# Hybrid decoder layer on 8 cores: the residual's first half placed over the last input weight, the x chunks and the squares, and fetched when the projections end

## The chip, the cores and the metric

The kernel runs on the 8 cores of one Trainium2 chip, one launch, no exchange between cores: each core takes one of 4 sequences and every second block of 128 of its query rows. The metric is the device time in microseconds of the slowest core. Engines are called PE (TensorE), ACT (ScalarE), DVE (VectorE), POOL (GpSimd) and SP (SyncE, which here only issues transfers).

## What is computed

```python
def reference(x, ...):                     # x: (4, 4096, 1024) float32
    h = rmsnorm(x, norm_mix_g)
    q, k, v, lru_u, lru_g = jnp.split(h @ w_in, ...)         # 5 x 512 columns
    attn_out = diff_attention(q, k, v, lam, subln_g, ...)    # 4 heads, two softmax maps, ALiBi, causal
    u = causal_depthwise_conv(lru_u, conv_w, conv_b)
    lru_out = rg_lru(u, ...) * gelu(lru_g)                   # recurrence over the sequence
    x = x + concat(attn_out, lru_out) @ w_out
    x = x + square(relu(rmsnorm(x) @ w_up)) @ w_down         # 1024 -> 4096 -> 1024
    return rmsnorm(x, final_g)
```

## The kernel before

**Stages.** A core projects all 4096 tokens of its sequence in 8 chunks of 512 (X0 and X1 hold them in turn, in bf16; WIN0 to WIN4 hold the five input weights k, v, q, u, g). Chunk by chunk it writes K and V, the own queries (in AM), and the recurrence's input. The recurrence works in float32 arrays RI, W, UC, UB and GB: gates (`tz`, `ae` on ACT), `W` and `bx` on POOL, one table-heavy pair `sg` on ACT (a square root of W and a gelu of GB), four scans `sc` on DVE, and `mx` on POOL, which writes the product to LM. Attention is cut into 544 units of two key blocks: `S` (scores, PE), `ex` (exponential to one of 6 PT buffers, ACT), `PV` (values, PE). There are 3 score banks. The 2048 own tokens then go through the output projection and the MLP in two halves f = 0 and 1, each in two parts tt of 512 tokens: `wo` (8 groups of 8 matmuls per tt), `up` and `dn` (4 rounds of 16 groups each). The MLP of f = 0 is worked while attention still runs, as filling between units.

**A wo group.** A group takes one of 3 PSUM banks F0 to F2, has a half "a" and a half "b" of 4 matmuls of 512 columns, and gives its bank back when DVE's `woe` (L1161) has added it to the residual in X10 (f = 0) or over K (f = 1). So a fourth group can't begin before the first `woe`, and `woe` needs the residual there: SP's `xr` (L1441) fetches it from xo, 2 MB per tt. POOL's `hm` (L1364) then scales it to HM0, ACT's `sx` (L915) squares it to SQX.

**Memory.** The arrays of the projections (sA) and those of the MLP (sB) share addresses. In sB the order is WS0, WS1, R, D4M, HM0, X10, SQX, RBM. X10 lies over the recurrence's arrays there, so `xr` for f = 0 waits until `mx`, the last carry and the last `ucb` are done. WS0 and WS1 (the MLP's weights, fetched and cast to bf16 by POOL's queue, L1369, two 1 MB pieces a set) lie over WIN0 to WIN3.

**Order.** `make_plan` runs a small event model: each item has an engine, a duration, a priority and the items it comes after; of the items that are ready the engine takes the one of lowest priority number. The order so found is written out as each engine's static program, and semaphore waits are put in by hand in the functions of `build_program` (`residual`, `gained`, `sp_program`). Where the model sees PE idle for over 0.8 us, `fill` puts dummy matmuls (L664) ahead of the item, to keep the clock up. The model's times decide the order alone.

Of the kernel before, what the change touches and what calls it, by code (L numbers as in the profile page):

```python
# [202 lines left out]
def make_plan():  # L203
    P = Plan()
# [135 lines left out]
    def slices(S):  # L340
        return [("wsd2", S, 0), ("wsd2", S, 1)]

    for f in range(2):
        for tt in range(2):
            P.add("SP", ("xr", f, tt), 0.1, 0, lru_done if f == 0 else [("S", NU - 1), ("PV", NU - 1)])
            P.add("DQ", ("xrd", f, tt), 7.5, 40.5 + 9 * f, [("xr", f, tt)])
            ps = [4 * f + 2 * tt, 4 * f + 2 * tt + 1]
            mixed = [("te", 4 * p + h) for p in ps for h in range(4)] + [("mx", p) for p in ps]
            for n in range(8):
                g = ("wo", f, tt, n)  # L350
                group(g, 1.727, 200 + 100 * f, slices(9 * f) + mixed)
                P.add("DVE", ("woe", f, tt, n), 0.61, 0, [fin(g), ("xrd", f, tt)], give=g)
                P.add("POOL", ("hm", f, tt, n), 0.85, 1, [("woe", f, tt, n)])
        for k in range(4):
            Su, Sd = 9 * f + 1 + 2 * k, 9 * f + 2 + 2 * k
            for tt in range(2):
                for n in range(8):
                    g = ("up", f, k, tt, n)
                    q = ((f * 4 + k) * 2 + tt) * 8 + n
                    qo = q - NR  # L360
                    old = [("upa", qo // 64, qo // 16 % 4, qo // 8 % 2, qo % 8)] if qo >= 0 else []
                    group(g, 1.727, 200 + 100 * f + 10 * (2 * k + 1) + tt, slices(Su) +
                          [("hm", f, tt, c8) for c8 in range(8)] + [fin(("mbc", f, 0, tt))])
                    P.add("DVE", ("upr", f, k, tt, n), 0.69, 0, [fin(g), ("mrb", f, 0, tt)] + old, give=g)
                    war = [("wo", f, tt, x) for x in range(8)] if k == 0 else [("dn", f, k - 1, tt, x)
                                                                              for x in range(8)]
                    P.add("ACT", ("upa", f, k, tt, n), 0.54, 1, [("upr", f, k, tt, n)] + [fin(x) for x in war])
                for n in range(8):
                    g = ("dn", f, k, tt, n)
                    group(g, 1.727, 200 + 100 * f + 10 * (2 * k + 2) + tt, slices(Sd) +  # L370
                          [("upa", f, k, tt, x) for x in range(8)])
                    P.add("DVE", ("dne", f, k, tt, n), 0.61, 0, [fin(g), ("hm", f, tt, n), ("sx", f, 0, tt, n // 4)],
                          give=g)
        for w in range(2):
            for tt in range(2):
                q = norm_seq(f, w, tt)
                for hh in range(2):
                    src = [("woe", f, tt, 4 * hh + x) if w == 0 else ("dne", f, 3, tt, 4 * hh + x) for x in range(4)]
                    old = [("F", ("mst",) + NORMS[q - 1], "ab"[hh])] if q else lru_done
                    P.add("ACT", ("sx", f, w, tt, hh), 1.8, 1.1, src + old)  # L380
                group(("mst", f, w, tt), 0.82, 2, [("sx", f, w, tt, 0)], [("sx", f, w, tt, 1)])
                P.add("DVE", ("mms", f, w, tt), 0.2, 0.1, [fin(("mst", f, w, tt))], give=("mst", f, w, tt))
                P.add("POOL", ("mpw", f, w, tt), 1.0, 0, [("mms", f, w, tt)])
                P.add("DVE", ("md4", f, w, tt), 0.7, 0.1, [("mpw", f, w, tt)] +
                      ([fin(("mbc",) + NORMS[q - 1])] if q else []))
                group(("mbc", f, w, tt), 0.88, 2, [("md4", f, w, tt)])
                old = ([("upr", f, 3, tt, x) for x in range(8)] if w else
                       ([("y", 0, tt, x) for x in range(8)] if f else []))
                P.add("ACT", ("mrb", f, w, tt), 0.52, 0, [fin(("mbc", f, w, tt))] + old, give=("mbc", f, w, tt))
        for tt in range(2):  # L390
            for n in range(8):
                P.add("DVE", ("y", f, tt, n), 0.67, 0.6, [("mrb", f, 1, tt), ("sx", f, 1, tt, n // 4)])
            for hh in range(2):
                P.add("SP", ("yd", f, tt, hh), 0.1, 0, [("y", f, tt, 4 * hh + x) for x in range(4)])
                P.add("DQ", ("ydd", f, tt, hh), 5.0, 0, [("yd", f, tt, hh)])
# [32 lines left out]
def build_program(debug=False):  # L428
# [21 lines left out]
    with ExitStack() as es:  # L450
# [44 lines left out]
        with ExitStack() as sA:  # L495
            WIN = [sb(f"WIN{g}", [128, 8, 512], BF, sA) for g in range(5)]
            X = [sb(f"X{i}", [128, 8, 512], BF, sA) for i in range(2)]
            RI = sb("RI", [128, 8, 512], F32, sA)
            W = sb("W", [128, 4, 512], F32, sA)
            UC = [sb(f"UC{i}", [128, 512], F32, sA) for i in range(2)]  # L500
            UB = [sb(f"UB{i}", [128, 516], F32, sA) for i in range(2)]
            GB = sb("GB", [128, 4, 256], F32, sA)
            SQ = sb("SQ", [128, 4, 512], BF, sA)
            RB = [sb(f"RB{i}", [128, 512], F32, sA) for i in range(2)]
            UCB = [sb(f"UCB{i}", [128, 512], BF, sA) for i in range(2)]
            wgate_b = sb("wgate_b", [128, 8, 128], BF, sA)
            D4 = sb("D4", [128, 4, 128], F32, sA)

        with ExitStack() as sB:
            WS = [sb(f"WS{i}", [128, 8, 1024], BF, sB) for i in range(2)]  # L510
            R = [sb(f"R{i}", [128, 512], F32, sB) for i in range(NR)]
            D4M = sb("D4M", [128, 4, 128], F32, sB)
            HM0 = sb("HM0", [128, 2, 8, 512], BF, sB)
            X10 = sb("X10", [128, 2, 8, 512], F32, sB)
            SQX = sb("SQX", [128, 8, 512], BF, sB)
            RBM = [sb(f"RBM{i}", [128, 512], F32, sB) for i in range(2)]
        RT, IT = RI[:, 0:4, :], RI[:, 4:8, :]
# [744 lines left out]
        def pool_program(e):  # L1262
# [97 lines left out]
            def gained(f, tt, n):  # L1360
                w.wait_ge(s_woe, count["woe", f, tt, n])
                if f:
                    w.wait_ge(s_pv, NU)
                e.tensor_scalar(out=HM[f][:, tt, n, :], in0=X1[f][:, tt, n, :], scalar1=pcol(PC_GMLP + n), scalar2=1.0,  # L1364
                                op0=ALU.mult, op1=ALU.mult).then_inc(s_hm, 1)

# [46 lines left out]
        def sp_program(e):  # L1413
            w = Lane(e)
            for key in order["SP"]:
                kind, a = key[0], key[1:]
                if kind == "wst":
                    g, q = a
                    if g in (WQ, WU):
                        c = int(g == WU)  # L1420
                        chunk_half(w, c, 0)
                        chunk_half(w, c, 1)
                        w.wait_ge(s_sq, count["sq", c, 1])
                    elif g == WG:
                        casts_done(w, WK)
                    e.dma_start(out=stages[g][:, 4 * q:4 * q + 4, :],
                                in_=win[g][:, 4 * q:4 * q + 4, :]).then_inc(d_wst[g][q], 16)
                elif kind == "xs":
                    c, q = a
                    e.dma_start(out=x_stages[c][:, 4 * q:4 * q + 4, :],  # L1430
                                in_=xb[c][:, 4 * q:4 * q + 4, :]).then_inc(d_xs[c][q], 16)
                elif kind == "xr":
                    f, tt = a
                    if f == 0:
                        w.wait_ge(s_mx, total["POOL", "mx"])
                        w.wait_ge(s_car, total["DVE", "car"])
                        w.wait_ge(s_ucb, total["POOL", "ucb"])
                    else:
                        w.wait_ge(s_s, NU)
                        w.wait_ge(s_pv, NU)  # L1440
                    e.dma_start(out=X1[f][:, tt], in_=xo[f, tt]).then_inc(d_xr[2 * f + tt], 16)  # L1441
                elif kind == "yd":
                    f, tt, hh = a
                    w.wait_ge(s_y, upto([("y", f, tt, 4 * hh + x) for x in range(4)]))
                    e.dma_start(out=yT[f, tt][:, 4 * hh:4 * hh + 4, :],
                                in_=X1[f][:, tt, 4 * hh:4 * hh + 4, :]).then_inc(d_y, 16)
            w.wait_ge(d_y, 16 * total["SP", "yd"])
# [121 lines left out]
```

## Time and profile before

| | |
|---|---|
| median of 3 runs | 1129.1 us (1128.66 to 1222.91) |
| the profiled execution | 1126.27 us |
| its span, slowest core (7) | 1125.2 us |
| spans of the 8 cores | 1118.2 to 1125.2 us |
| PE busy | 1077.7 us, 96% |
| ACT busy | 622.7 us, 55% |
| DVE busy | 598.4 us, 53% |
| POOL busy | 273.7 us, 24% |
| DMA traffic, mean | 69 GB/s |
| share of the 16 DMA engines' span | 22.2% POOL's queue, 8.1% SP's |

A row of the timeline gives the start, the length, engine, line, operation and tiles, a count where equal instructions are merged, and in brackets the idle time before it with what ended it. Matmuls overlap, so the distance between two starts and not the length of one tells the pace. PEclk is the granted clock of PE: 1.00 is the upper of its two levels (2.4 GHz), 0.50 the lower one (1.2 GHz).

### The profile page before, as it was taken

How to read it: one execution, taken by the hardware profiler on the slowest of the kernel's cores; microseconds unless marked ns; L12 is line 12 of the kernel's file. 1: busy time of each engine (PE TensorE's matmuls, PEld its weight loads, DVE VectorE, ACT ScalarE, POOL GpSimd, SP SyncE). 2: the span in 40 equal slices, each digit the busy share in tenths (PEclk: the TensorE clock that was granted, in tenths of full speed). 3: DMA queues.
4: the chain of work that ended last, by engine and by line, in shares of the span. 5: the costliest groups of instructions: out<-in, count | busy, mean ns of one | idle time of the engine just before them, and what ended most of it. 6: DMA issues, size and time to landing. Idle time of an engine off the chain costs nothing.

```text
span 1125.2 us, 25573 instructions; the slowest of 8 cores (1118.2 to 1125.2 us)
## 1 busy us (share of the span) xinstructions
PE 1077.7 (96%) x9178; PEld 666.7 (59%) x9178; DVE 598.4 (53%) x1147; ACT 622.7 (55%) x924; POOL 273.7 (24%) x358
## 2 busy tenths in 40 slices
PE   9988989899999999998999999999999999999995
PEld 7555557577768576867777744444444544444443
DVE  3587868777767556664332343344347343333435
ACT  4558488898999889799889703030322311121221
POOL 2444354554444334234220000000005100000000
PEclk9999899999999999998999999999999999999998
DMA  9820020220110200444003084444448444444403
GB/s 279 266 39 2 8 32 6 35 39 2 15 25 3 39 2 1 77 77 150 3 10 69 11 216 75 75 75 75 75 75 225 75 76 76 75 75 75 75 1 150
DMA packets 11066, 77.69 MB, mean 69 GB/s; under 512 B 1216, under 2 KB 1216, under 8 KB 3008
## 3 DMA queue, kind: packets, MB, share of 16 engines
q0 software_dynamic: 7056, 44.31, 22.2%
q1 hardware_dynamic: 3744, 31.46, 8.1%
q8 instruction: 77, 1.26, 0.5%
q14 instruction: 45, 0.37, 0.1%
q10 hardware_dynamic: 144, 0.29, 0.1%
HBM read 111.97 MB, written 8.39 MB: 107 GB/s over the span
## 4 chain that ended last, share of the span: by engine, by line
PE 75%; DVE 10%; DMA 6%; issue 5%; ACT 2%; POOL 1%; DVEq 0%; SPq 0%; POOLq 0%; ACTq 0%
PE F L658 51%; PE O L801 9%; PE S L780 8%; DVE UC L1067 3%; PE F L725 2%; DMA V<-win 2%; DMA X<-xb 2%; DMA K<-win 2%; PE F L651 1%; DVE OC L1119 1%; PE F L731 1%; DVE UB L1057 1%; DVE JK L1133 1%; PE F L699 1%; DVE K L1203 1%
## 5 line engine op out<-in xcount | busy, mean ns | idle before, releaser
L900 ACT ACTIVATE PT<-S,CST 128x512 bf16<-128x512 f32 x512 | 325.5, 696 | 44.5 <-PE S L780 40.7
L801 PE MATMUL O<-V,PT 128*128 128x129 bf16 x2176 | 213.1, 222 | 8.3 <-ACT PT L900 5.5
L780 PE MATMUL S<-QP,K 128*128 128x128 bf16 x2176 | 210.9, 221 | 0.9 <-ACT PT L900 0.4
L801 PEld LDWEIGHTS O<-V,PT 128*128 128x128 bf16 x2176 | 153.4, 99 | 54.2 <-issue 20.4
L1171 DVE SCALAR_TENSOR_TENSOR R<-F,RBM 128x512 f32<-128x512 f32 x128 | 88.3, 691 | 148.3 <-PE F L658 148.0
L936 ACT ACTIVATE AM<-R 128x512 bf16<-128x512 f32 x64 | 40.2, 629 | 226.3 <-DVE R L1171 226.3
L780 PEld LDWEIGHTS S<-QP,K 128*128 128x128 bf16 x2176 | 147.1, 99 | 16.0 <-issue 5.7
L658 PE MATMUL F<-AM,WS 128*128 128x512 bf16 x640 | 154.1, 379 | 1.7 <-DVE X L1179 1.2
L658 PE MATMUL F<-LM,WS 128*128 128x512 bf16 x640 | 154.4, 379 | 0.0
L658 PE MATMUL F<-X,WIN 128*128 128x512 bf16 x512 | 130.9, 386 | 3.9 <-DVE K L1022 2.1
L658 PE MATMUL F<-HM,WS 128*128 128x512 bf16 x512 | 115.6, 379 | 0.0
L658 PE MATMUL F<-V,WS 128*128 128x512 bf16 x512 | 112.5, 379 | 0.0
L658 PEld LDWEIGHTS F<-AM,WS 128*128 128x128 bf16 x640 | 60.9, 98 | 73.7 <-issue 6.7
L658 PEld LDWEIGHTS F<-LM,WS 128*128 128x128 bf16 x640 | 61.8, 98 | 71.7 <-issue 1.1
L1369 POOL DMA_DIRECT2D WS<-wml x36 | 19.8, 551 | 342.1 <-PE F L658 342.0
L1067 DVE SCALAR_TENSOR_TENSOR UC<-UB,CST,UC 128x512 f32<-128x512 f32 x96 | 80.2, 835 | 17.1 <-POOL UC L1315 9.7
L658 PEld LDWEIGHTS F<-V,WS 128*128 128x128 bf16 x512 | 50.1, 98 | 60.5 <-issue 0.6
L658 PEld LDWEIGHTS F<-HM,WS 128*128 128x128 bf16 x512 | 49.0, 98 | 54.1
L936 ACT ACTIVATE LM<-R 128x512 bf16<-128x512 f32 x64 | 40.2, 629 | 69.6 <-DVE R L1171 69.6
L1179 DVE TENSOR_TENSOR X<-F,X 128x512 f32<-128x512 f32 x64 | 44.2, 691 | 60.6 <-PE F L658 56.5
L1179 DVE TENSOR_TENSOR K<-F,K 128x512 f32<-128x512 f32 x64 | 44.2, 691 | 60.0 <-PE F L658 57.1
L658 PEld LDWEIGHTS F<-X,WIN 128*128 128x128 bf16 x512 | 46.6, 99 | 46.3 <-issue 10.4
(124 smaller groups left out, 1259.0 us busy)
## 6 DMA issues: line engine op xcount, KB each, us to landing
WS<-wml POOLq DMA_DIRECT2D x36, 1024.0 KB, 14.0
X<-xb POOLq DMA_DIRECT2D x12, 512.0 KB, 8.0
K<-win SPq DMA_DIRECT2D x4, 1024.0 KB, 18.9
X<-xo SPq DMA_DIRECT2D x2, 2048.0 KB, 13.0
K<-xo SPq DMA_DIRECT2D x2, 2048.0 KB, 14.7
yT<-X SPq DMA_DIRECT2D x4, 1024.0 KB, 6.7
yT<-K SPq DMA_DIRECT2D x4, 1024.0 KB, 3.9
RI<-xb SPq DMA_DIRECT2D x2, 1024.0 KB, 9.9
```

What stands on the lines that cost most here:

```text
L651: ins = e.matmul(B[:, s:s + 1], lhsT=src[:, c0 + c, s * 128:(s + 1) * 128], rhs=ones_bf[:, 0:1], start=(half == "a" and s == 0 and c == 0) ...
L658: ins = e.matmul(B, lhsT=lhs(c), rhs=rhs(c), start=(c == 0), stop=(c == 7))
L699: ins = e.matmul(B[:], lhsT=ones_f[:], rhs=D4M[:].rearrange("p s t -> p (s t)"), start=True, stop=True)
L725: ins = e.matmul(B[:, y * 256:(y + 1) * 256], lhsT=WIN[wi][:, j, b0:b0 + 128], rhs=own(XC[:, j, :]), start=(j == 0), stop=(j == 7))
L780: ins = e.matmul(B[:, c0:c0 + 128], lhsT=kT, rhs=Qp[:, q0:q0 + 128], start=(x == 0 and m == 0), stop=(x == 1 and m == 1 and not is_diag(n)))
L801: ins = e.matmul(O[:, m, o0:o0 + 129], lhsT=Pt[:, p0:p0 + 128], rhs=V[:, kb, h, :], start=(u == 0 and x == 0), stop=(x == 1 and is_diag(n)))
L900: ins = e.activation(out=Pt[:], in_=B[:], func=AF.Exp, bias=BT[:, col:col + 1], scale=0.125)
L936: e.activation(out=act_place(f, n, tt), in_=R[q % NR][:], func=AF.Square).then_inc(s_upa, 1)
L1067: ins = e.scalar_tensor_tensor(out=o[:], in0=u[:, 1 + k:513 + k], scalar=pcol(PC_CW + cg * 4 + k), in1=o[:], op0=ALU.mult, op1=ALU.add)
L1171: e.scalar_tensor_tensor(out=R[q % NR][:], in0=F[bank["up", f, k, tt, n]][:], scalar=0.0, in1=RBM[tt][:], op0=ALU.max, op1=ALU.mult).then_ ...
L1179: e.tensor_tensor(out=X1[f][:, tt, n, :], in0=F[bank["dn", f, k, tt, n]][:], in1=X1[f][:, tt, n, :], op=ALU.add).then_inc(s_dne, 1)
L1369: e.dma_start(out=WS[Sx % 2][:, 4 * part:4 * part + 4, :], in_=wml[Sx % 9][:, 4 * part:4 * part + 4, :]).then_inc(d_ws[Sx % 2], 16)
```

## The change

X10 moves in sB from behind HM0 to right behind WS0 and WS1, and HM0 behind it. In sA, SQ and RB move up to stand behind X0 and X1. X10's first half (tt = 0) then lies over WIN4 and X0, its second over X1, SQ and RB; HM0 lies over RI. So `xr` for f = 0 waits for the last matmul groups that read the chunks 6 and 7 and for the last squares, and for tt = 1 also for the last readers of RB, and no longer for the recurrence; instead `hm` waits for the recurrence's end. The plan gets the same rules.

```diff
+    chunk7 = [fin(g) for g in groups_of(7)]
+    x10_free = [[fin(g) for g in groups_of(6)] + chunk7,
+                chunk7 + [fin(("st", 7))] + [("kev", 7, h) for h in range(4)] + [("uev", 7, cg) for cg in range(4)] +
+                [("qev", 7, i) for i in range(2)] + [("gev", 7, i) for i in range(2)]]
...
-            P.add("SP", ("xr", f, tt), 0.1, 0, lru_done if f == 0 else [("S", NU - 1), ("PV", NU - 1)])
+            P.add("SP", ("xr", f, tt), 0.1, 0, x10_free[tt] if f == 0 else [("S", NU - 1), ("PV", NU - 1)])
...
-                P.add("POOL", ("hm", f, tt, n), 0.85, 1, [("woe", f, tt, n)])
+                P.add("POOL", ("hm", f, tt, n), 0.85, 1, [("woe", f, tt, n)] + (lru_done if f == 0 else []))
...
             WS = [sb(f"WS{i}", [128, 8, 1024], BF, sB) for i in range(2)]
+            X10 = sb("X10", [128, 2, 8, 512], F32, sB)
+            HM0 = sb("HM0", [128, 2, 8, 512], BF, sB)
             R = [sb(f"R{i}", [128, 512], F32, sB) for i in range(NR)]
             D4M = sb("D4M", [128, 4, 128], F32, sB)
-            HM0 = sb("HM0", [128, 2, 8, 512], BF, sB)
-            X10 = sb("X10", [128, 2, 8, 512], F32, sB)
...
+                else:
+                    w.wait_ge(s_mx, total["POOL", "mx"])
+                    w.wait_ge(s_car, total["DVE", "car"])
                 e.tensor_scalar(out=HM[f][:, tt, n, :], in0=X1[f][:, tt, n, :], scalar1=pcol(PC_GMLP + n), scalar2=1.0,
...
                     if f == 0:
-                        w.wait_ge(s_mx, total["POOL", "mx"])
-                        w.wait_ge(s_car, total["DVE", "car"])
-                        w.wait_ge(s_ucb, total["POOL", "ucb"])
+                        w.wait_ge(s_f, f_upto(groups_of(6) + groups_of(7) + [("st", 7)]))
+                        w.wait_ge(s_sq, total["ACT", "sq"])
+                        if tt:
+                            rb_unread(w, 6)
+                            rb_unread(w, 7)
+                            w.wait_ge(s_rb, total["ACT", "rb"])
```

The plan's order changes from the fourth `wo` group on. On PE, right behind the second half of the third `wo` group, there stood before (F is a bank of a group, S a score bank, O the value banks):

```order
L658 MATMUL F1<-LM,WS0 128x512 x4
L801 MATMUL O<-V,PT3 128x129 x4
L780 MATMUL S0<-QP2,K 128x128 x4
L780 MATMUL S1<-QP2,K 128x128 x4
L801 MATMUL O<-V,PT4 128x129 x4
L801 MATMUL O<-V,PT5 128x129 x4
L780 MATMUL S2<-QP2,K 128x128 x4
```

With the change there stand in the same place:

```order
L663 MATMUL F1<-LM,WS0 128x512 x4
L669 MATMUL F2<-ones_bf 128x128 x20
L663 MATMUL F2<-AM,WS0 128x512 x4
L663 MATMUL F0<-AM,WS0 128x512 x4
L663 MATMUL F2<-LM,WS0 128x512 x4
L663 MATMUL F0<-LM,WS0 128x512 x4
L663 MATMUL F1<-AM,WS0 128x512 x4
L806 MATMUL O<-V,PT3 128x129 x4
L785 MATMUL S0<-QP2,K 128x128 x4
```

Before, 34 units of attention stood in a row until the fourth `wo` group; now 20 dummy matmuls and five halves of the groups four to six come first, and from there on a half stands between every three units. On DVE, behind the last head of the pass before (L1155), there stood before the four scans, the carry, a head's queries and its end, and then the first residual sums:

```order
L1155 TENSOR_SCALAR AM<-F1,CST 128x256
L1090 SCALAR_TENSOR_TENSOR RI<-RI,CAR 128x512 x4
L1095 COPY CAR<-RI 128x4
L1104 COPY QP2<-AM 64x256
L1105 COPY QP2<-AM 64x256
L1117 RECIPROCAL RL<-O 128x4
```

With the change:

```order
L1160 TENSOR_SCALAR AM<-F1,CST 128x256
L1166 TENSOR_TENSOR X10<-F2,X10 128x512
L1166 TENSOR_TENSOR X10<-F0,X10 128x512
L1166 TENSOR_TENSOR X10<-F1,X10 128x512
L1166 TENSOR_TENSOR X10<-F2,X10 128x512
L1166 TENSOR_TENSOR X10<-F0,X10 128x512
L1095 SCALAR_TENSOR_TENSOR RI<-RI,CAR 128x512
L1166 TENSOR_TENSOR X10<-F1,X10 128x512
L1095 SCALAR_TENSOR_TENSOR RI<-RI,CAR 128x512 x3
L1166 TENSOR_TENSOR X10<-F2,X10 128x512
L1100 COPY CAR<-RI 128x4
```

Five residual sums now stand ahead of the first scan, a sixth ahead of the other three.

## Rows read from the trace of the kernel before

**Rows 1.** The page: span, and busy time of the engines.

```profile
span 1125.2 us, 25573 instructions; the slowest of 8 cores (1118.2 to 1125.2 us)
...
PE 1077.7 (96%) x9178; PEld 666.7 (59%) x9178; DVE 598.4 (53%) x1147; ACT 622.7 (55%) x924; POOL 273.7 (24%) x358
```

**Rows 2.** Busy times by stretch: stretch, length, engines; then PEclk, DMA share, GB/s.

```profile
504.70:531.70 27.00, 20.70 (x277) 18.38 (x277) 12.45 (x22) 25.84 (x41) 10.51 (x8) 0.87 0.37 126
531.70:586.00 54.30, 54.21 (x667) 40.62 (x665) 17.13 (x46) 45.66 (x71) 12.13 (x18) 1.00 0.04 17
```

**Rows 3.** Groups of PE instructions from 504.6 to 531.69.

```profile
L780 PE MATMUL S<-QP,K 128*128 128x128 bf16 x136 | 13.3, 235 | 0.6 <-ACT PT L900 0.4
L801 PE MATMUL O<-V,PT 128*128 128x129 bf16 x136 | 13.3, 237 | 5.7 <-ACT PT L900 5.5 <-DVE OC L1123 0.2
```

**Rows 4.** PE's timeline: last projection, pace at full clock, the pause.

```profile
490.00 1.04 PE L725 MATMUL F<-X,WIN 128*128 128x256 bf16 x8
...
491.10 0.39 PE L780 MATMUL S<-QP,K 128*128 128x128 bf16 x4
491.32 0.39 PE L801 MATMUL O<-V,PT 128*128 128x129 bf16 x4
...
501.93 1.02 PE L658 MATMUL F<-AM,WS 128*128 128x512 bf16 x4
502.79 0.39 PE L801 MATMUL O<-V,PT 128*128 128x129 bf16 x4
...
503.69 1.03 PE L658 MATMUL F<-LM,WS 128*128 128x512 bf16 x4
510.19 0.59 PE L801 MATMUL O<-V,PT 128*128 128x129 bf16 x4 [5.48 <-ACT PT L900]
```

**Rows 5.** ACT's timeline around the last square root and gelu.

```profile
502.40 1.28 ACT L883 ACT_TABLE_LOAD   x1
...
509.36 1.84 ACT L900 ACTIVATE PT<-S,CST 128x512 bf16<-128x512 f32 x3
```

**Rows 6.** Two stretches behind 504.7, columns as in rows 2.

```profile
504.70:510.20 5.50, 0.02 (x2) 0.04 (x2) 0.57 (x1) 5.45 (x6) 2.01 (x2) 0.85 0.00 0
510.20:515.00 4.80, 4.80 (x46) 4.80 (x47) 4.80 (x3) 3.73 (x7) 4.76 (x3) 0.50 0.00 0
```

**Rows 7.** DVE's timeline: the four scans, and the first residual sums.

```profile
509.63 7.59 DVE L1090 TENSOR_TENSOR_SCAN RI<-RI,CAR 128x512 f32<-128x512 f32 x4 [7.84 <-POOL RI L1341]
...
530.14 1.89 DVE L1161 TENSOR_TENSOR X<-F,X 128x512 f32<-128x512 f32 x3 [3.73 <-DMA X<-xo]
```

**Rows 8.** SP: issue of the residual's two parts, their landing on core 7, then core 0.

```profile
519.89 2.81 SPq L1441 DMA_DIRECT2D X<-xo  x2
...
DMA to landing us min/median/max: 10.2/13.0/15.8
...
DMA to landing us min/median/max: 7.8/10.8/13.8
```

**Rows 9.** POOL's timeline: set 1 of the weights, its landing; the last mix.

```profile
488.03 1.18 POOL L1369 DMA_DIRECT2D WS<-wml  x2 [0.52 <-PE F L658]
...
DMA to landing us min/median/max: 10.2/12.3/14.4
...
517.36 2.35 POOL L1350 TENSOR_TENSOR LM<-RI,GB 128x1024 bf16<-128x1024 f32 x1 [2.40 <-DVE RI L1090]
```

**Rows 10.** The second half's residual: issue, landing, and the weights issued beside it.

```profile
643.96 0.80 SPq L1441 DMA_DIRECT2D K<-xo  x2
...
DMA to landing us min/median/max: 9.8/14.7/19.6
...
651.60 1.16 POOL L1369 DMA_DIRECT2D WS<-wml  x2 [3.57 <-PE F L658]
```

**Rows 11.** The page's DMA queues: packets, MB, share of 16 engines (q0 POOL's, q1 SP's).

```profile
q0 software_dynamic: 7056, 44.31, 22.2%
q1 hardware_dynamic: 3744, 31.46, 8.1%
```

More of the change, by code:

```diff
@@ L497, in build_program @@
             X = [sb(f"X{i}", [128, 8, 512], BF, sA) for i in range(2)]
+            SQ = sb("SQ", [128, 4, 512], BF, sA)
+            RB = [sb(f"RB{i}", [128, 512], F32, sA) for i in range(2)]
             RI = sb("RI", [128, 8, 512], F32, sA)
@@ L502, in build_program @@
             GB = sb("GB", [128, 4, 256], F32, sA)
-            SQ = sb("SQ", [128, 4, 512], BF, sA)
-            RB = [sb(f"RB{i}", [128, 512], F32, sA) for i in range(2)]
             UCB = [sb(f"UCB{i}", [128, 512], BF, sA) for i in range(2)]
```

## The prediction

> **What bounds the kernel now.** I read the page first, then the busy times by stretch, then the timelines of PE, ACT, DVE, SP and POOL around the place of the change. The page says that PE is busy for 1077.7 of 1125.2 us [rows 1]: the time is PE's work at full clock plus whatever PE loses, and a change that adds or removes no work can only move the losses. The stretches show where they are: from 531.7 to 586.0 PE is busy for 54.21 of 54.30 us at clock 1.00, but from 504.7 to 531.7 for 20.70 of 27.00 at a mean clock of 0.87 [rows 2].
>
> That stretch is the one in which PE has attention alone. The reader should see three things. ACT leaves the exponentials at 502.40 for the square root and the gelu with their table loads, and is back at 509.36 [rows 5]; PE, out of PT buffers, starts nothing after 503.69 and stands for 5.48 us until 510.19 [rows 4]. Then its clock is at the lower level, 0.50, for 4.8 us [rows 6]. Then it goes at ACT's pace. How much is lost in all: the stretch holds 136 score and 136 value matmuls [rows 3], 34 of each set of four. At full clock a set takes 0.22 to 0.23 us (491.10 to 491.32) [rows 4], so 68 sets are 15.4 us, and with the few other matmuls about 15.7. The stretch lasted 27.0, so **11.3 us are lost**: 5.5 in the pause, some 2.4 to the clock (half of 4.8) and the rest to ACT's pace.
>
> Why no `wo` group fills it: three groups hold the three banks, and the first residual sum runs at 530.14, released by the transfer X<-xo [rows 7], which SP issued at 519.89 and which landed 10.2 us later [rows 8]. SP had waited for the mix at 517.36, 2.35 us long [rows 9].
>
> **The change, step by step.**
>
> 1. *The issue moves.* The last projection matmuls start at 490.00 and take 0.87 to 1.04 us [rows 4]. The first part's wait then ends: issue at about **491.1** instead of 519.9. Nothing stands behind it in SP's queue but the second part, whose extra wait is for DVE's last reading of RB (`gev`) and ends about a microsecond later. The squares and RB's writes are long done.
>
> 2. *The landing, the unknown.* Alone, the first part took 10.2 us on core 7 and 7.8 on core 0, the second 5.6 more on core 7 (15.8 less 10.2) [rows 8]. Now it is not alone: weight set 1 is issued at 488.03 and its second piece lands 14.4 us after its issue, at about 503.1 [rows 9]. The trace has one such meeting. The second half's residual is issued at 643.96 and the weights at 651.60; the first part, nearly alone, landed after 9.8 us, the second after 19.6, so with weights beside it 2 MB took 9.8 us where 5.6 are the rule: 4.2 more [rows 8, 10]. I add that: the first part lands 7.8 to 10.2 plus 4.2 us after 491.1, at 503.1 to 505.5. I take **504.3**. The bound below is 7.8 alone, 498.9, which gives no more than 503.1 does, since PE isn't there before 504.7. The bound above is the rival's below.
>
> 3. *PE.* Its order is the old one until the third group's second half (503.69, done at about 504.7). The dummies write the first group's bank, so they wait for the first sum: landing, then 0.63 us of DVE (1.89 for three) [rows 7] and 0.2 us of signalling. Start at 504.3 + 0.9 = 505.2: a wait of **0.5 us**. The 20 dummies cost 20/4 of a score set, **1.1 us**. Five halves at 0.86 (501.93 to 502.79) [rows 4] are 4.3 us of work that has to be done anyhow. They end at 510.6, when ACT has been back since 509.36. So the pause is filled, and attention goes on 0.4 us later than before. With waits of 0.5 us in place of 5.48, I expect no fall of the clock.
>
> 4. *Behind it.* Three units are 6 sets, 1.36 us, plus a half of 0.86: 2.2 us of PE for three exponentials, which ACT does in 1.84 [rows 5]. So PE, not ACT, is the bound from here on, as it is from 531.7 on.
>
> 5. *DVE and the added wait.* The first five sums stand before the first scan; the fifth needs the fourth and fifth groups, done at about 509.7, so the scans begin at about 510.9 instead of 509.63. The sixth sum stands before scans two to four and needs a half that ends at about 512.9. Scans were 1.9 us each beside POOL's work (7.59 for four) [rows 7]: the last ends between 518 and 520, and the mix 2.35 us later, at 520.5 to 522.5. What now waits for it is `hm` on POOL, behind which stand only the roots of a norm and of a head, and ACT's first square of the residual, which ACT reaches at about 521 with all later exponentials behind it. Between no wait and 1.5 us, partly covered by 6 PT buffers. For this and the norm's first small matmuls I put **0.7 us**.
>
> 6. *Moved at no cost:* HM0, SQ and RB only change addresses. Weight set 1 is slowed by the same meeting, to about 514, but `up` begins only after all 16 `wo` groups, some 45 us later. Set 2 follows the groups and keeps its distance. If the cover were gone, each late microsecond would be PE's.
>
> Sum: 11.3 lost before, 0.5 + 1.1 + 0.7 = 2.3 lost after: **9.0 us less**. The span goes from 1125.2 to 1116.2 and this execution from 1126.27 to 1117.3. The median of the runs stands 2.8 us above the profiled execution; I take the difference over unchanged: 1129.1 - 9.0 = **1120.1 us**.
>
> **A rule that speaks against step 2.** From the rows: a packet of q0 costs 22.2% x 16 x 1125.2 / 7056 = 0.57 us of one DMA engine, one of q1 8.1% x 16 x 1125.2 / 3744 = 0.39 us [rows 11]. If each engine took one packet of each queue in turn, SP's queue would get 0.39 / 0.96 = 0.41 of the time, and the first part's 5.6 us would take 13.7, 8.1 more instead of 4.2. It would land at 491.1 + 7.8 to 10.2 + 8.1 = 507.0 to 509.4. This in turn is what the Trainium skill says ("DMA: Bandwidth & Descriptors", section "Queues, rings and completion order"): each DMA engine goes round the queues that have work, a whole packet at a time. Against it stands the measured meeting, where SP's share was 5.6 / 9.8 = 0.57 [rows 8, 10]; but it is one meeting, with the weights' start inside it.
>
> **Rivals.**
>
> *Late landing.* By the alternation just worked out, at 508.2: PE waits 4.4 us, the losses are 4.4 + 1.1 + 0.7 = 6.2, and if the clock falls as it did after 5.48 us another 2.4 [rows 6]. The gain is 5.1 or 2.7 us: 1124.0 to 1126.4.
>
> *The recurrence's tail.* The mix comes after 522.5, because DVE waits for PE's halves between scans and PE for DVE's sums. ACT then holds exponentials for 1 to 4 us more: 1121 to 1124. For it: scans of 1.9 us where the planner counts 1.42. Against it: PE's order leaves two `wo` halves ahead of the first norm matmul.
>
> *Slower.* The place is the wait of the dummies, which hold attention behind them. If the two parts of the residual share the engines evenly with each other and with the weights, the first lands with the last: at 491.1 the weights alone have 12.0 us to go (to 503.1) and the residual alone needs 15.8 [rows 8, 9]; one after the other that is 518.9 at the latest. PE then waits 15.1 us, 19.3 are lost with the clock, and the time is 8 us above before, 1137. It decides from a landing at 510.9 on. Against it: the two parts landed 5.6 us apart, not together.
>
> *Nothing happens.* Another wait holds SP back until the recurrence is done. No row supports it; the time would be about 1129.
>
> **How the numbers follow.** Forecast 0.62 (1118.5 to 1121.5), late landing 0.18, recurrence's tail 0.13, slower 0.04, nothing 0.03. The predicted time is the likeliest case's. The range of 8 in 10 runs from 1118.0, where landing and tail cost nothing and the median's offset wanders a little, to 1125.0, in the middle of the late landing. A measurement of this kernel tells about 2% from no change, and 2% are 22.6 us: more than the 11.3 that can be won at all. So within 2% 0.97, faster 0.01, slower 0.02.
>
> **What would show it.** SP's X<-xo row stands near 491 and its first landing 12 to 14.5 us later (step 2; over 16 is the late rival). PE's row that is released by DVE's first sum has an idle time under 1.5 us, and no 5.48 us pause is left. PEclk is 1.00 from 504 to 532 (step 3). The scans begin near 511 and the mix ends before 522.5; ACT's square of X has no long idle time (step 5). The prediction is wrong if the slowest core's span falls by under 6 us or by over 11, or if PE shows a new loss outside 500 to 530.

## The result and the profile after

| | before | after |
|---|---|---|
| median, runs of both on one chip | 1130.07 us | 1127.27 us |
| the profiled execution | 1126.27 us | 1128.44 us |
| its span, slowest core | 1125.2 us (core 7) | 1127.3 us (core 3) |
| spans of the 8 cores | 1118.2 to 1125.2 us | 1113.6 to 1127.3 us |

The ratio of the times is 0.997, with a 95% interval of [0.996, 0.9979]. That is 3.4 us less (0.3% of 1130), where 9.0 were forecast. Some executions of either kernel fall into a slower state at a lower clock: the ratio, here and below, uses the fast ones alone, whose medians are 1129.53 and 1125.47, while the table's medians take in all. The page after, to lay beside [rows 1]:

```profile
span 1127.3 us, 25623 instructions; the slowest of 8 cores (1113.6 to 1127.3 us)
...
PE 1078.5 (96%) x9198; PEld 665.6 (59%) x9198; DVE 597.0 (53%) x1147; ACT 622.1 (55%) x924; POOL 271.3 (24%) x358
```

PE does what it did before, and the 20 dummies (9198 for 9178). So again only its losses can have moved. SP's timeline of core 3 has the issue where step 1 put it, right behind the last projection's matmuls, but the landing much later than forecast:

```profile
490.28 1.29 SPq L1452 DMA_DIRECT2D X<-xo  x2
...
DMA to landing us min/median/max: 18.8/21.4/24.0
...
654.10 0.80 SPq L1452 DMA_DIRECT2D K<-xo  x2
844.27 21.23 SPq L1456 DMA_DIRECT2D yT<-X  x4
```

The first part landed 18.8 us after its issue, at 509.1, and the second 24.0 us after it. In [rows 8] these were 10.2 and 15.8. PE's timeline there, where [rows 4] had the pause:

```profile
502.81 1.03 PE L663 MATMUL F<-LM,WS 128*128 128x512 bf16 x4
509.97 2.29 PE L669 MATMUL F<-ones_bf 128*128 128x128 bf16 x20 [6.14 <-DVE X L1166]
512.06 2.87 PE L663 MATMUL F<-AM,WS 128*128 128x512 bf16 x8
514.76 1.89 PE L663 MATMUL F<-LM,WS 128*128 128x512 bf16 x8
516.49 1.03 PE L663 MATMUL F<-AM,WS 128*128 128x512 bf16 x4
517.35 0.39 PE L806 MATMUL O<-V,PT 128*128 128x129 bf16 x4
```

The pause of 5.48 us for ACT is gone, and one of 6.14 us for the first residual sum stands in its place. Behind it the clock is at its lower level. The busy times by stretch (columns as in [rows 2]), with three later stretches that will be needed:

```profile
490.00:508.00 18.00, 13.53 (x145) 9.14 (x142) 8.78 (x22) 17.34 (x24) 5.44 (x7) 0.98 1.01 223
508.00:514.00 6.00, 4.03 (x25) 2.87 (x26) 1.89 (x3) 2.32 (x4) 4.25 (x4) 0.50 0.98 369
514.00:532.00 18.00, 18.00 (x205) 12.76 (x204) 11.19 (x14) 12.41 (x17) 7.55 (x9) 1.00 0.02 5
...
680.00:690.00 10.00, 10.00 (x45) 4.33 (x43) 4.15 (x6) 3.56 (x6) 0.00 (x0) 0.91 0.81 157
790.00:800.00 10.00, 10.00 (x44) 4.30 (x43) 3.27 (x5) 3.57 (x6) 0.00 (x0) 0.91 0.99 188
```

PEclk is 0.50 from 508 to 514. The 20 dummies therefore take 2.1 us instead of 1.1, and the two halves behind them 2.7 instead of 1.7. The DMA engines are busy without a gap up to 514, where before they stood still in the pause (0.00, [rows 6]).

**A measure inside one trace.** The spans of the 8 cores mix what happens at this place with what differs elsewhere. The distance from the start of the last projection's matmuls to the first issue of the output (SP, L1456) holds the same work in both kernels, but for the 20 dummies. On core 3 it is read from the 844.27 above and from the last start in this group of PE's instructions:

```profile
L730 PE MATMUL F<-X,WIN x96: 270/273/273, 419.5 to 489.9; 128*128 128x256 bf16 x96
```

That is 844.27 - 489.9 = 354.4 us. Before it was 353.6 to 354.3 on all 8 cores, mean 353.9. After, it runs from 348.5 (core 1) to 354.4 (core 3), mean 351.6. So the mean core gained 2.3 us between these two points and the slowest nothing. I call it **the inner distance** below. PE's wait for the first sum was 3.0 to 6.4 us, according to the core; core 1 is the shortest:

```profile
PE F L669 <- DVE X L1166: 3.0, 1, 3.0
```

Cores 2 and 3 lost another 2.5 us: from the issue of K<-xo to the output (654.10 to 844.27 on core 3) they took 190.2 us and the other six 187.6, with PE busy throughout and the clock at 0.91 in the two late stretches above. That loss belongs to this execution and not to the change: in the same kernel run again it is 187.6 on all 8 cores. Without it the mean inner distance is 351.0, 2.9 less than before, and that of core 3 is 351.9.

### The profile page after: what moved, and what is told of

Its sections match the earlier page's. It is cut to its first block, busy times and chain, and to the rows that moved or that the text cites. A ratio compares the mean times of both kernels' runs of the same rounds, so it can differ in the third digit from the quotient of the medians.

```text
span 1127.3 us, 25623 instructions; the slowest of 8 cores (1113.6 to 1127.3 us)
## 1 busy us (share of the span) xinstructions
PE 1078.5 (96%) x9198; PEld 665.6 (59%) x9198; DVE 597.0 (53%) x1147; ACT 622.1 (55%) x924; POOL 271.3 (24%) x358
## 4 chain that ended last, share of the span: by engine, by line
PE 76%; DVE 8%; DMA 7%; issue 4%; ACT 2%; POOL 2%; DVEq 0%; SPq 0%; POOLq 0%; ACTq 0%
PE F L663 52%; PE O L806 9%; PE S L785 8%; DMA X<-xb 3%; PE F L730 2%; DVE UC L1072 2%; DMA K<-win 2%; DMA X<-xo 2%; ACT SQ L852 1%; PE F L656 1%; DVE JK L1138 1%; DMA RI<-xb 1%; PE F L736 1%; DVE OC L1124 1%; PE F L704 1%
## 5 line engine op out<-in xcount | busy, mean ns | idle before, releaser
L663 PE MATMUL F<-HM,WS 128*128 128x512 bf16 x512 | 118.8, 385 | 0.0
L663 PE MATMUL F<-V,WS 128*128 128x512 bf16 x512 | 115.0, 385 | 0.0
## 6 DMA issues: line engine op xcount, KB each, us to landing
K<-win SPq DMA_DIRECT2D x4, 1024.0 KB, 18.9
```

What stands on the lines that cost most here:

```text
L663: ins = e.matmul(B, lhsT=lhs(c), rhs=rhs(c), start=(c == 0), stop=(c == 7))
```

## The experiments

The theory: the residual's transfer, issued early, meets weight set 1 (POOL's queue, issued 3.1 us before it, at 487.14 on core 3) and each DMA engine divides itself between them, so that both are late. What is lost is the wait, and the clock behind it. The rivals: the new order itself costs as much as it saves (sums before scans, halves before attention), the dummies cost it, or the early place of the transfer is slow for another reason. Ratios are to the kernel before on the same chip.

**The changed kernel again**, for a base beside the others. No edit.

> The changed kernel again, beside the others on the same chip. Both theories: 2 to 5 us under before (0.996 to 0.998), the residual's first part landing 15 to 19 us after its issue, PE's wait for DVE's first sum 3 to 6.5 us.

Measured: 1123.75 us, ratio 0.9966 [0.9953, 0.9979]. Landing 16.3 to 18.9 us after issue, waits 3.7 to 6.3 us, inner distance 350.3 to 352.2, mean 351.6. The late landing is no matter of one execution.

**The weights behind the recurrence.** POOL issues set 1 behind the last mix:

```diff
+    pool = [k for k in order["POOL"] if k[:2] != ("ws", 1)]
+    at = pool.index(("mx", 7)) + 1
+    order["POOL"] = pool[:at] + [("ws", 1, 0), ("ws", 1, 1)] + pool[at:]
```

> Weight set 1 is issued behind the recurrence's mix instead of at the projections' end; PE's order and the 20 dummies stay. Theory 'turns' (the residual lands late because it shares the DMA engines with set 1): the first part lands 7.5 to 10.5 us after its issue, PE's wait for the first sum is under 1.5 us, the clock stays at 1.00, and the time is 8 to 10 us under before (ratio 0.991 to 0.993). Theory 'order' (what is won is given back by the new order: the sums ahead of the scans, the squares, the later mix): the landing gets better but the time stays within 2 us of the changed kernel's.

Measured: 1119.92 us, 0.9934 [0.9912, 0.9956]. With the engines to itself, the first part landed 7.7 to 10.2 us after its issue, and PE waited nowhere for the first sum. The landing on core 7:

```profile
DMA to landing us min/median/max: 7.9/10.7/13.6
```

The inner distance is 347.2 to 349.6, mean 348.6. That is shown: the meeting is the cause of the wait. But the time fell a little less than expected, and the best versions below have 343.9: another 4.6 us were missing. DVE's and POOL's timelines of core 7:

```profile
514.27 4.12 DVE L1112 COPY QP<-AM 64x256 bf16<-64x256 bf16 x1 [1.11 <-PE S L791]
518.40 0.65 DVE L1113 COPY QP<-AM 64x256 bf16<-64x256 bf16 x1
```

```profile
513.07 1.18 POOL L1380 DMA_DIRECT2D WS<-wml  x2
514.29 4.68 POOL L1375 TENSOR_SCALAR HM<-X,CST 128x512 bf16<-128x512 f32 x7
```

A copy of queries took 4.12 us on every core. In the changed kernel it took 0.22. DVE's sums behind it were late, PE waited 1.4 us for a sum and 1.0 us for a square of the residual, and the clock fell again (0.76 from 520 to 525, 0.93 from 525 to 532). Three things had come together: POOL's issue up to 514.25, the run of `hm` from 514.29, and the copy from 514.27.

**The residual in pieces.** The first part becomes 4 transfers of 512 KB with a semaphore each, and a sum waits for its own piece. The weights stay where they were.

```diff
-                w.wait_ge(d_xr[2 * f + tt], 16)
+                w.wait_ge(d_xr[2 * f + tt] if f or tt else d_xp[n // 2], 16)
...
+                        for q in range(4):
+                            e.dma_start(out=X1[0][:, 0, 2 * q:2 * q + 2, :],
+                                        in_=xo[0, 0][:, 2 * q:2 * q + 2, :]).then_inc(d_xp[q], 16)
```

> The residual's first part is fetched by four transfers of 512 KB, each sum waits for its own piece; set 1 stays where it is. Theory 'turns': the first piece needs a quarter of 13.7 us, so it lands some 6 to 8 us after the issue, near 498; the fourth group starts at about 505 without a wait, the second and third sum have their pieces too, and the time is 8 to 10 us under before (0.991 to 0.993). A rival, 'one lump' (pieces land together because each engine works on all of them): the wait stays at 3 us or more and the time is that of the changed kernel. Theory 'order': within 2 us of the changed kernel.

Measured: 1116.27 us, 0.9901 [0.9878, 0.9925], inner distance 344.0 to 345.6. The size of the first landing was a miss: the first piece, a quarter of the bytes, landed 11.7 to 14.5 us after its issue. It was nearly enough: no wait on three cores, 0.6 to 1.9 us on the others. PE of core 0:

```profile
499.72 0.81 PE L664 MATMUL F<-LM,WS 128*128 128x512 bf16 x3
500.37 1.28 PE L670 MATMUL F<-ones_bf 128*128 128x128 bf16 x20
501.49 1.89 PE L664 MATMUL F<-AM,WS 128*128 128x512 bf16 x8
```

**Without the dummies.** The changed kernel with the 20 dummy matmuls taken out, which compute nothing that is used:

```diff
+    P.fill.pop(("F", ("wo", 0, 0, 3), "a"), None)
```

> The 20 dummy matmuls ahead of the fourth group are left out. They lie behind the wait and ran at the low clock, 2.1 us. If they only cost their time: 1 to 2 us under the changed kernel. If the clock's return needs them: the fourth group's matmuls run at the low clock for as long, and the time is that of the changed kernel within 0.5 us.

Measured: 1122.38 us, 0.9954 [0.994, 0.9969]; inner distance on the mean 349.8, 1.8 us less than with them, or 1.2 once the late loss of cores 2 and 3 is taken off. They are a small part of the missing gain, not its cause: the wait of 3.4 to 6.7 us stays without them. They stand behind that wait, not in it, so they don't hold the clock up either. The halves then run at the lower level themselves (core 0):

```profile
510.22 3.57 PE L664 MATMUL F<-AM,WS 128*128 128x512 bf16 x8 [6.65 <-DVE X L1167]
513.59 2.49 PE L664 MATMUL F<-LM,WS 128*128 128x512 bf16 x8
```

**The old order with the early transfer.** In the plan the residual is available when the recurrence is done, as before; SP's waits stay those of the change.

```diff
-            P.add("SP", ("xr", f, tt), 0.1, 0, x10_free[tt] if f == 0 else [("S", NU - 1), ("PV", NU - 1)])
+            P.add("SP", ("xr", f, tt), 0.1, 0, lru_done if f == 0 else [("S", NU - 1), ("PV", NU - 1)])
...
-                P.add("POOL", ("hm", f, tt, n), 0.85, 1, [("woe", f, tt, n)] + (lru_done if f == 0 else []))
+                P.add("POOL", ("hm", f, tt, n), 0.85, 1, [("woe", f, tt, n)])
```

> The new places and the early fetch, but the plan's items and so the order on every engine are those of before: the fourth group follows 34 units of attention, the sums stand behind the scans. The residual lands at 510 at the latest, 20 us before its first sum now runs. Both theories: the early landing by itself brings nothing, the pause of 5.5 us and the low clock stay, ratio 0.998 to 1.002. Should it be under 0.996, the wait for the transfer at 530 was itself worth something.

Measured: 1125.33 us, 0.9982 [0.9969, 0.9995]; inner distance 353.6 to 354.3, as before, and the pause of 5.5 us stands on every core. PE's waits on core 0:

```profile
PE O L806 <- ACT PT L905: 5.5, 1, 5.5
```

An early transfer alone gives nothing at this place; the 2.0 us of the ratio don't show in the inner distance, and what they are is open. What the changed kernel gains there comes from the new order.

**One after the other.** SP waits for the weights to have landed, then issues the residual:

```diff
+                        w.wait_ge(d_ws[1], 32)
```

> As changed, but SP issues the residual only when weight set 1 has landed, near 503. Theory 'turns' in its plain form (shared engines do the same work in the same time, one after the other costs the first part little): first part lands at 503.1 + 7.8 to 10.2 = 511 to 513.5, 2 to 4.5 us later than shared (508 to 509), PE's wait 8 to 10.5 us, time 2 to 4.5 us above the changed kernel, so within 2 us of before (0.998 to 1.002). This also tests the recorded point of decision, a landing at 510.9. A rival, 'two queues are slower than one': the landing is no later than shared, and the time is that of the changed kernel.

Measured: 1126.75 us, 1.0 [0.9988, 1.0012]. Each transfer is at its own speed again (8.7 to 9.8 us after issue), but the issue moved to 493.9 to 501.6. The waits are 6.3 to 9.4 us and the inner distance 351.5 to 355.1. SP's rows of core 2 and PE's wait there:

```profile
493.88 1.15 SPq L1453 DMA_DIRECT2D X<-xo  x2
...
DMA to landing us min/median/max: 9.8/12.0/14.2
```

```profile
PE F L669 <- DVE X L1166: 7.5, 1, 7.5
```

On this core the landing comes 20.5 us after the last projection's matmuls (493.88 + 9.8 - 483.2), and the inner distance is 353.9, what it was before. Cores with a later landing lose: core 6 lands at 22.4 and has 355.1. So the change loses from a landing of about 20.5 us on. On core 7 of the kernel before (490.8) that is 511.3, about where the prediction's rival put it, 510.9. And it is the total of bytes ahead of the sum that costs: in turn the first part lands 19.4 to 22.4 us after the last projection, mixed 16.0 to 19.4.

**The weights in POOL's pause.** Set 1 goes ahead of the first `bx` of chunk 7, where POOL stands waiting for ACT's gelu:

```diff
-    at = pool.index(("mx", 7)) + 1
+    at = pool.index(("bx", 7, 0))
```

(The other two lines are those of the weights behind the recurrence.)

> Weight set 1 is issued in POOL's idle time ahead of the recurrence's last products (some 501 on the changed kernel's clock), so neither beside the residual's fetch nor beside POOL's run of hm and DVE's small copies. PE's order and dummies stay. Theory 'turns' (the landing is the whole loss): landing 7.5 to 10.5 us after issue, no wait for the first sum, DVE's copy of the queries back at 0.2 to 0.7 us, from the last projection to the first output transfer 344 to 345 us (before 353.9, changed kernel 348.5 to 354.4), ratio 0.990 to 0.992. Theory 'order': 348 us or more again, as with the weights behind the mix, where a DVE copy took 4.1 us.

Measured: 1114.96 us, 0.9897 [0.9877, 0.9916]. The inner distance is 343.8 to 344.1 on all cores, 9.9 us less than before (on core 5 834.11 - 490.2 = 343.9). PE, SP and POOL of core 5:

```profile
L733 PE MATMUL F<-X,WIN x200: 269/273/273, 302.5 to 490.2; 128*128 128x256 bf16 x100
...
503.87 1.28 PE L672 MATMUL F<-ones_bf 128*128 128x128 bf16 x20
504.98 1.89 PE L666 MATMUL F<-AM,WS 128*128 128x512 bf16 x8
506.71 1.89 PE L666 MATMUL F<-LM,WS 128*128 128x512 bf16 x8
```

```profile
834.11 21.23 SPq L1459 DMA_DIRECT2D yT<-X  x4
```

```profile
501.23 1.18 POOL L1380 DMA_DIRECT2D WS<-wml  x2
507.51 5.87 POOL L1349 TENSOR_TENSOR RI<-RI,W 128x512 f32<-128x512 f32 x4 [5.10 <-ACT GB L893]
```

No wait before the dummies, all at full clock, and the issue is in front of an idle time of POOL of 5.10 us. This version beats both kernels with three lines in the order, the one before by 1%.

**Pieces without dummies.** The two edits together.

> Four pieces for the first part, and no dummies ahead of the fourth group. Where pieces leave no wait (three of eight cores) the dummies are 1.1 us of plain cost; where they leave a wait of 0.6 to 1.9 us, the clock stays at 1.00 in both. From the last projection to the first output 343 to 344.3 us, 1.1 us under the pieces alone, ratio 0.989 (0.987 to 0.991). If the dummies held the clock: 1 us over the pieces alone instead.

Measured: 1115.37 us, 0.991 [0.9882, 0.9938], inner distance 344.1 to 344.6. Taking the dummies out of a kernel that no longer waits was to give their 1.1 us. It did on the cores that had waited (345.3 to 345.6 became 344.1 to 344.6). It didn't on those that had no wait, where the distance stays 344.0 to 344.1; PE of core 0 now waits for ACT as long:

```profile
PE O L808 <- ACT PT L907: 1.2, 1, 1.2
```

**All three edits**, the weights in the pause, the pieces, and no dummies.

> All three at once: set 1 in POOL's idle time, four pieces, no dummies. With set 1 away the wait for the first sum is gone already, and without dummies PE only waits longer for ACT's return (1.2 us where pieces left no wait). So no more is to be had: 343.5 to 344.1 us from the last projection to the first output, ratio 0.989 to 0.991, the same as set 1 in the idle time alone. If the dummies were a cost there: 1.1 us less, 342.8.

Measured: 1114.78 us, 0.9892 [0.9861, 0.9924]; inner distance 343.9 to 344.0. The first piece lands 4.0 to 6.9 us after its issue, and nobody needs it so early. No more than the weights in the pause alone.

**The weights behind ten `hm`.** The same as behind the recurrence, but ten `hm` later in POOL's order:

```diff
+    at = pool.index(("hm", 0, 1, 1)) + 1
```

> Weight set 1 is issued yet later than behind the mix: behind the tenth hm, in an idle stretch of POOL. Theory 'copy' (behind the mix, DVE's copy of the queries took 4.1 us because it met POOL writing the transfer's descriptors between the mix and the run of hm): here the copy is back at 0.2 to 0.7 us, the wait of 1.4 us for a sum and of 1.0 us for the squares are gone, and the time is that with set 1 in the idle time ahead, 343.9 to 344.5 us from last projection to first output, ratio 0.989 to 0.991. Rival 'late weights' (what was lost there came from set 1 being late or beside attention): 348 us again or more.

Measured: 1115.08 us, 0.9895 [0.9868, 0.9921], inner distance 343.9 to 344.6. DVE and POOL of core 7:

```profile
517.97 0.53 DVE L1112 COPY QP<-AM 64x256 bf16<-64x256 bf16 x1 [1.11 <-PE S L791]
```

```profile
517.07 5.36 POOL L1375 TENSOR_SCALAR HM<-X,CST 128x512 bf16<-128x512 f32 x8 [0.24 <-DVE CAR L1103]
...
527.75 1.19 POOL L1380 DMA_DIRECT2D WS<-wml  x2
```

The copy takes 0.53 us with the run of `hm` right beside it. So the 4.6 us missing with the weights behind the recurrence came with the place of POOL's issue, right ahead of that run. They did not come from `hm` beside the copy as such, nor from issuing the weights late.

## Why the prediction missed, step by step

**The bound and what is lost** held. 11.3 us lost in the stretch was the ceiling; the kernel with the weights in the pause wins 9.9 of them and leaves 1.4. Without a wait the prediction left 1.1 + 0.7 = 1.8.

**Step 1, the issue moves** to about 491: held, 490.28 on core 3, 0.4 us behind the last projection's last start.

**Step 2, the landing, failed, and with it the time.** The term was "4.2 more" for the weights beside it. Measured against the same transfers alone (7.7 to 10.2 us), the first part landed at 15.6 to 19.0 us, on core 3 18.8, at 509.1 instead of 504.3. It is the rival's landing: by the alternation 507.0 to 509.4. The prediction itself had called a landing over 16 us after the issue the sign of that rival.

The one meeting from which the 4.2 came was misread. The prediction took the whole second part of the residual as moved beside the weights. But by core 7's packets in that trace, the weights, issued at 651.60 [rows 10], move nothing before 655.5, and by then 3.13 of the residual's 4.19 MB were through. Only the last 1.07 MB met the weights. So the 4.2 us were the price of half a part and not of a whole one; an estimate by the same rate gives about 8.4 us for a whole part. In the changed kernel the whole part meets them. The queues of core 3 from 495 to 510 (packets, MB, share of the 16 engines' time):

```profile
q0 software_dynamic: 165, 1.22, 52.3%
q1 hardware_dynamic: 163, 2.41, 47.0%
```

SP's queue (q1) moves 2.41 MB in 15 us, 161 GB/s, where alone it moved 2.1 MB in 5.6 us [rows 8], 375 GB/s.

The Trainium skill ("DMA: Bandwidth & Descriptors", section "Queues, rings and completion order") says that an engine with work in several queues serves them in rotation, a whole packet from each. By that rule, the trace agrees: 163 packets of one queue to 165 of the other in these 15 us.

That the rival's landing was so near (18.8 us on core 3 against the 15.9 to 18.3 of the alternation) is in part luck. It priced a packet by the mean of the whole run, 0.57 and 0.39 us [rows 11]; in this stretch they take 0.76 and 0.69 us (52.3% and 47.0% of 16 x 15 us), so that SP's queue has 0.47 of the time and not 0.41. In return its first packet moves at about 494, 3.7 us after the issue, against 1.7 us on core 3 with the weights behind the recurrence. For that later start the prediction had no term.

**Step 3, the wait and the clock.** The order came as described and the wait is where it was placed, before the dummies, but it is 3.0 to 6.4 us long and not 0.5. "I expect no fall of the clock" hung on that 0.5 and fell with it: the dummies cost 2.1, not 1.1, and the two halves behind them 1.0 more. On core 3: 6.1 + 2.1 + 1.0 = 9.2 us of the 11.3 are given back there, which leaves 2.1, and the dips between 680 and 800 take 2.5.

**Step 4** held: from 514 to 532 PE is busy for 18.00 of 18.00 us at clock 1.00. That in the old stretch the last 16 us went at ACT's pace is over. The kernel with the old order shows the other side of it: all 11.3 stay lost.

**Step 5, the tail of the recurrence,** was shifted by the landing but did no harm. On DVE and POOL of core 3:

```profile
517.36 1.27 DVE L1095 TENSOR_TENSOR_SCAN RI<-RI,CAR 128x512 f32<-128x512 f32 x1
...
520.44 3.63 DVE L1095 TENSOR_TENSOR_SCAN RI<-RI,CAR 128x512 f32<-128x512 f32 x3
```

```profile
524.21 2.36 POOL L1355 TENSOR_TENSOR LM<-RI,GB 128x1024 bf16<-128x1024 f32 x1 [11.96 <-DVE RI L1095]
```

The scans began 6.5 us later than forecast, because the landing was late, and the mix ended at 526.6, behind the 522.5 from which the tail's rival was to cost 1 to 4 us. So the condition of that rival came about, by another way than the one it named, and its price did not: behind the dummies PE of core 3 waits only 0.3 us in all until the end of attention. The scans took 1.2 to 1.3 us each and not the 1.9 of [rows 7].

**Step 6, "moved at no cost",** is right in its letter and missed the point. Weight set 1 landed 24.5 us after its issue (core 3) and PE never waited for it. But the same meeting that it took without harm was what made the residual late. The freedom of the weights, some 45 us in the prediction's own words, was the remedy: they could simply be issued later.

**The time.** The late rival (1124.0 to 1126.4, a gain of 2.7 to 5.1 us) has the measured 3.4 us inside, and its mechanism was the one that ran: late landing, wait, and the lower clock behind it. The inner distance explains 2.3 to 2.9 us of the 3.4; the remainder is not placed. The inner distance agrees within 0.7 us over the cores before and within 0.3 with the weights in the pause. When the transfers meet it spreads over 1.9 us in the run again, and over 5.9 in the first one, or 3.7 without the dips.

## What to carry to other kernels

When a transfer is moved forward, look first at what the queues already carry at its new place, and count the bytes ahead of the semaphore that is waited for: here 2.1 MB of weights beside the 2.1 MB that were waited for turned 7.7 to 10.2 us into 15.6 to 19.0. A load with slack that meets a load without is to be moved behind it, and put ahead of an idle time of its issuing engine; a smaller first piece does nearly as much. When a share is read from one meeting in a trace, take off first what moved before the other queue began. A dummy that waits for the same thing as the work behind it keeps no clock up: here the 20 ran at 0.50 themselves.

## What was not expected of the hardware

- **A copy of 64x256 bf16 took 4.12 us** on DVE where POOL had just issued a DMA (513.07) and went on with seven `hm`, against 0.22 to 0.56 at this place in the versions whose issue stood elsewhere. The Trainium skill ("SBUF — State Buffer", section "SBUF: two separate sides") says that a DVE operation in a two-port mode and a GpSimd operation exclude each other for the whole length of one. The direction agrees: DVE stood while POOL worked, over six `hm` of 0.67 us; in which mode the copy ran no run shows. But `hm` was beside the copy in the short case too. There the copy began 0.90 us after the run (517.97 and 517.07); in the long one the issue had pushed the run back so that both began within 0.04 us. Whether the issue itself or that coincidence makes the stall was not tried.
- **The cores of a pair are not alike.** In 0/1, 2/3, 4/5 and 6/7 one core reaches its last projection 3 to 6 us sooner than the other, each counted from its own first instruction; which of the two it is changes from run to run. Alone, 2 MB land 7.5 to 7.9 us after issue on the leading core and 9.9 to 10.4 on the trailing one. The prediction had taken its two figures, 7.8 of core 0 and 10.2 of core 7, without knowing what parts them. The gap is gone where SP waits for the weights (8.7 to 9.8 and 9.3 to 9.6), so it may hang on what else is in flight at the time. No run took a partner away, so the reason stays open.
- **A quarter of the bytes is not a quarter of the time.** The first 512 KB took 11.7 to 14.5 us beside the weights and 4.0 to 6.9 alone.
- **Dummies ahead of a wait for ACT cost nothing.** Where nothing waited for the sum, removing 1.1 us of them brought 1.2 us of waiting for exponentials.
- **The clock dips on cores 2 and 3.** Two stretches of 10 us on core 3 have a granted clock of 0.91 with PE busy for 10.00 of 10.00 us. Inside the first, from 682 to 684, it is 0.81. Such dips cost 2.5 us in this execution; in no other profiled execution here does the time from K<-xo to the output differ over the cores by more than 0.02 us, and their cause is open.
